# First stage: the r projection as three passes of the rounded format, its parts made by ScalarE and GpSimd

### What does this kernel compute?

```python
xs = x[None] + xx[None] * mu[:, None, None, :]
rkv = jnp.einsum('nbtd,nde->nbte', xs[:3], w_rkv)
r, k, v = rkv[0], rkv[1], rkv[2]
xw, xa, xg = xs[3], xs[4], xs[5]
w_log = -jax.nn.softplus(-(w0 + jnp.tanh(xw @ w1) @ w2)) - 0.5
decay = jnp.exp(-jnp.exp(w_log.astype(f32)))
a = jax.nn.sigmoid(a0 + (xa @ a1) @ a2)
kk = (k * k_k).reshape(B, T, H, N).astype(f32)
kk = kk / jnp.maximum(jnp.sqrt(jnp.sum(kk * kk, axis=-1, keepdims=True)), 1e-12)
k = k * (1.0 + (a - 1.0) * k_a)
...
_, y = lax.scan(_rwkv7_step, S0, seq)   # over r, decay, k, v, -kk, kk * a
```

### Which lines change?

The r projection becomes three fp32r passes, in the same places of TensorE's order. ScalarE casts the weights of the four jobs to high parts (`r_round`, into parts of the arena that other work has left, the fourth over the first) and the mix to `rxh`. GpSimd subtracts: the low parts of the weights are written over the weights in `ringA` (`r_rest`), that of the mix over the mix. Since two high parts lie where `a5` is written, VectorE now writes `a5` last of its three operations, behind r job 2.

```diff
@@ -172,6 +172,7 @@
         early_in = sem("early_in")
         kp = {n: sem("kp_" + n) for n in ["wh", "wl", "xh", "xl"]}
         k_in = [sem("k_in%d" % u) for u in range(4)]
+        rp = {n: sem("rp_" + n) for n in ["wh", "wl", "xh", "xl"]}
         const_in = sem("const_in")
         late_in = sem("late_in")
         rows_in = sem("rows_in")
@@ -460,6 +461,13 @@
             if s < 2:
                 return by_k(ringA[:, 1, 2048 * s:2048 * s + 2048])
             return by_k(vtok if s == 2 else rows[:, 3072:5120])
+
+        rxh, rxl = over("rxh", "rows", 1024, [P, KT, T]), over("rxl", "ringB", 4096, [P, KT, T])
+        rwh = [over("rwh%d" % i, "arena", a, [P, 2048]) for i, a in enumerate((10240, 18432, 16384))]
+        rwh.append(rwh[0])
+
+        def r_unit(ap, s):
+            return by_k(ap[:, (a_at["w_r"] + s // 2) % 2, :])[:, :, 256 * (s % 2):256 * (s % 2) + 256]
 
         btk = R[2].rearrange("p (j c) -> p j c", j=2)
         eN = kT_
@@ -1077,17 +1085,21 @@
                     second(NCH[w] - 1, 1, last_one=True)
 
 
-            def feature_job(a0, j0, s, xi):
-
-                a, j = a0 + s // 2, j0 + s
-                if s % 2 == 0:
-                    wait_a(a)
-                b = job_bank(j)
+            def rate_job(s):
+
+                b = job_bank(J["r"][0] + s)
                 for q in range(2):
-                    for k in range(KT):
-                        o = k * 512 + (2 * (s % 2) + q) * P
-                        last = mm(ps[:, b, q * T:(q + 1) * T], ringA[:, a % 2, o:o + P],
-                                  xi[:, k, :], start=(k == 0), stop=(k == KT - 1))
+                    o = slice(q * P, q * P + P)
+                    for i, (w, v, rdy) in enumerate(((by_k(rwh[s][:, :]), rxh, rp["wh"]),
+                                                     (r_unit(ringAl, s), rxh, rp["wl"]),
+                                                     (by_k(rwh[s][:, :]), rxl, None))):
+                        if rdy is not None:
+                            pe.wait_ge(rdy, s + 1)
+                        if i != 1:
+                            pe.wait_ge(rp["xl" if i else "xh"], 1)
+                        for k in range(KT):
+                            last = mm(ps[:, b, q * T:(q + 1) * T], w[:, k, o], v[:, k, :],
+                                      start=(i == 0 and k == 0), stop=(i == 2 and k == KT - 1))
                 last.then_inc(job_rdy, 1)
 
             def bonus_part(b, p, c, i):
@@ -1257,9 +1269,8 @@
                                   lT[i * LORA:(i + 1) * LORA, 0:T], start=True, stop=True)
                         if q:
                             last.then_inc(done, 1)
-            pe.wait_ge(xs_rdy, 10)
             for s in range(4):
-                feature_job(a_at["w_r"], J["r"][0], s, fm(MIXES[4][1]))
+                rate_job(s)
                 if s == 0:
                     key_sums()
                 if s == 1:
@@ -2032,15 +2043,26 @@
                 o = slice(4 * half, 4 * half + 4)
                 act.wait_ge(xs_rdy, half + 1)
                 nc.scalar.copy(kxh[:, o, :], fm(MIXES[3][1])[:, o, :]).then_inc(kp["xh"], 1)
+            def r_round(s, free, n):
+
+                a = a_at["w_r"] + s // 2
+                act.wait_ge(a_loaded[a % 2], 32 * (a // 2 + 1))
+                act.wait_ge(free, n)
+                nc.scalar.copy(by_k(rwh[s][:, :]), r_unit(ringA, s)).then_inc(rp["wh"], 1)
+
             for s in range(2):
                 k_round(2 + s)
                 feature_copies(J["k"][0], kT_, [s])
+            r_round(0, kp["wl"], 3)
             feature_copies(J["k"][0], kT_, [2, 3])
+            act.wait_ge(xs_rdy, 10)
+            nc.scalar.copy(rxh[:, :, :], fm(MIXES[4][1])).then_inc(rp["xh"], 1)
             act.wait_ge(wk["ang"], 1)
             A_(cs2[:, :, :, :], cs2[:, :, :, :], ACT.Sin).then_inc(wk["cs"], 1)
             j = J["lora"][0]
             job(j, lambda p: A_(lT[0:LORA, 0:T], p[0:LORA, 0:T], ACT.Tanh),
                 lambda p: nc.scalar.copy(lT[LORA:2 * LORA, 0:T], p[LORA:2 * LORA, 0:T]))
+            r_round(1, job_rdy, J["k"][0] + 4)
             job(j + 1, lambda p: A_(sigg[:, 0:T], p[:, 0:T], ACT.Sigmoid),
                 lambda p: A_(sigg[:, T:T + CH], p[:, T:T + CH], ACT.Sigmoid))
             j = J["wz"][0]
@@ -2055,6 +2077,7 @@
                               bias=col("a0", 2 * s + q))
                 last.then_inc(wk["azo"], 1)
 
+            r_round(2, job_rdy, J["lora"][0] + 2)
             act.wait_ge(wk["ksum"], 1)
             act.wait_ge(wk["clean"], 1)
             A_(kinv, ps[:, 0, 0:CH], ACT.Sqrt).then_inc(wk["kroot"], 1)
@@ -2088,6 +2111,7 @@
                                    ).then_inc(wk["nev"], 1)
 
             r_copy(0)
+            r_round(3, job_rdy, J["r"][0] + 1)
             act.wait_ge(wk["lc"], 1)
             A_(eQ, zs, ACT.Exp).then_inc(wk["exp"], 1)
             act.wait_ge(wk["k2d"], 1)
@@ -2457,6 +2481,19 @@
             G.tensor_copy(X.rearrange("p c h n -> p (c h) n"), bc(cst("unit16"), 1, 2 * H)
                           ).then_inc(wk["clean"], 1)
             pool.wait_ge(wk["clean"], 1)
+
+            def r_rest(s):
+
+                pool.wait_ge(rp["wh"], s + 1)
+                G.tensor_tensor(r_unit(ringAl, s), r_unit(ringA, s),
+                                by_k(rwh[s][:, :]).bitcast(F32), ALU.subtract).then_inc(rp["wl"], 1)
+
+            r_rest(0)
+            pool.wait_ge(rp["xh"], 1)
+            G.tensor_tensor(rxl[:, :, :], fm(MIXES[4][1]), rxh[:, :, :].bitcast(F32), ALU.subtract
+                            ).then_inc(rp["xl"], 1)
+            for s in range(1, 4):
+                r_rest(s)
             pool.wait_ge(wk["ops"], 1)
             for L in lanes:
                 last = G.memset(L["masked"], 0.0)
@@ -2971,10 +3008,12 @@
             def by_chunk(ap):
                 return ap.rearrange("p (g t) -> p g t", t=CH)
 
-            V.scalar_tensor_tensor(a5, by_chunk(kkb), -1.0, by_chunk(eQ), ALU.mult, ALU.mult)
             link(V.tensor_tensor(aT, aT, kkb, ALU.mult))
             dve.wait_ge(wk["exp"], 2)
-            V.tensor_tensor(aT, aT, eN, ALU.mult).then_inc(wk["nab"], 1)
+            V.tensor_tensor(aT, aT, eN, ALU.mult)
+            dve.wait_ge(job_rdy, J["r"][0] + 3)
+            V.scalar_tensor_tensor(a5, by_chunk(kkb), -1.0, by_chunk(eQ), ALU.mult, ALU.mult
+                                   ).then_inc(wk["nab"], 1)
 
             def odd_blocks(half):
```

### What did one profiled run look like?

How to read it: one execution, slowest core, us unless ns; L and a number is a source line. 1 busy time by engine, 2 the same in 40 slices (tenths; PEclk the granted TensorE clock), 3 DMA queues, 4 the chain that set the end, 5 groups by cost and what they waited for, 6 DMA issues and landing times.

```text
span 1343.2 us, 23639 instructions
## 1 busy us (share of the span) xinstructions
PE 1310.0 (98%) x9400; PEld 1130.5 (84%) x9400; DVE 936.9 (70%) x1637; ACT 655.5 (49%) x1008; POOL 104.6 (8%) x106
## 2 busy tenths in 40 slices
PE   7999999999999999999999998999999999999999
PEld 7887987888888988888888886888888888888887
DVE  6972456877777765877777697766666786676664
ACT  4532224644445685544445577543434568544431
POOL 0004062000000020000001020000001042000000
PEclk9999999999999999999999999999999999999999
DMA  9532113655543233555551550975531431573610
GB/s 309 162 126 84 47 66 122 224 188 187 187 160 111 93 126 123 201 189 188 188 186 63 188 189 1 340 271 190 186 135 54 165 122 67 220 282 141 235 63 32
DMA packets 113320, 208.51 MB, mean 155 GB/s; under 512 B 3920, under 2 KB 57552, under 8 KB 112720
## 3 DMA queue, kind: packets, MB, share of 16 engines
q1 hardware_dynamic: 113232, 207.28, 44.8%
HBM read 206.21 MB, written 1.05 MB: 154 GB/s over the span
## 4 chain that ended last, share of the span: by engine, by line
PE 87%; DVE 5%; ACT 5%; DMA 1%; issue 1%; POOL 0%; SPq 0%; ACTq 0%; DVEq 0%; POOLq 0%
PE ps L1047 21%; PE ps L994 19%; PE ps L899 11%; PE ps L999 10%; PE ps L1120 2%; PE ps L1089 2%; PE ps L1204 2%; PE ps L1469 2%; PE ps L1377 1%; PE ps L970 1%; ACT Ah L1915 1%; DVE Al L2721 1%; PE ps L1513 1%; DMA ringA<-in_w_k 1%; PE ps L1527 1%
## 5 line engine op out<-in xcount | busy, mean ns | idle before, releaser
L994 PE MATMUL ps<-hTx,Ah 128*128 128x512 f32 x1088 | 270.7, 391 | 0.0
L2728 DVE TENSOR_TENSOR Al<-ringA,Ah 128x2048 fp32r<-128x2048 f32 x74 | 169.3, 2288 | 97.2 <-ACT Ah L1925 97.2
L994 PEld LDWEIGHTS ps<-hTx,Ah 128*128 128x128 f32 x1088 | 199.7, 188 | 38.5
L999 PEld LDWEIGHTS ps<-hTx,Al 128*128 128x128 f32 x1152 | 156.7, 190 | 10.6
L1960 ACT COPY xn<-ps 128x512 f32<-128x512 f32 x72 | 42.3, 587 | 244.1 <-PE ps L999 236.8
L999 PE MATMUL ps<-hTx,Al 128*128 128x256 f32 x1152 | 160.7, 282 | 0.0
L1925 ACT CAST Ah<-ringA 128x2048 fp32r<-128x2048 f32 x76 | 145.7, 1916 | 13.1 <-PE ps L899 10.3
L1934 ACT CAST Bh<-ringB 128x1024 fp32r<-128x1024 f32 (+1 forms) x76 | 107.1, 1410 | 89.5 <-PE ps L1047 89.5
L899 PE MATMUL ps<-Ah,hTx 128*128 128x512 f32 (+1 forms) x576 | 136.6, 388 | 2.8 <-ACT Ah L1915 1.4
L2735 DVE TENSOR_TENSOR Bl<-ringB,Bh 128x1024 fp32r<-128x1024 f32 (+1 forms) x76 | 127.0, 1670 | 10.6 <-ACT Bh L1934 10.2
L1047 PE MATMUL ps<-Bh,hidh 128*128 128x512 f32 x416 | 129.9, 392 | 1.1 <-issue 1.1
(11 more groups left out here) (449 smaller groups left out, 2053.8 us busy)
## 6 DMA issues: line engine op xcount, KB each, us to landing
ringA<-in_ffn_w_in SPq DMA_DIRECT2D x44, 1024.0 KB, 7.5
ringA<-in_mlp_w SPq DMA_DIRECT2D x32, 1024.0 KB, 7.6
ringB<-in_mlp_w SPq DMA_DIRECT2D x32, 1024.0 KB, 6.9
ringB<-in_ffn_w_out SPq DMA_DIRECT2D x44, 512.0 KB, 4.2
ringA<-in_diff_w_in SPq DMA_DIRECT2D x12, 1024.0 KB, 6.3
ringA<-in_dsa_w_in SPq DMA_DIRECT2D x8, 1024.0 KB, 6.2
ringA<-in_w_r SPq DMA_DIRECT2D x4, 1024.0 KB, 8.1
ringA<-in_w_v SPq DMA_DIRECT2D x4, 1024.0 KB, 7.0
```

Source lines behind the costliest of these rows:

```text
L994: mm(o.rearrange("p (i t) -> p i t", i=2), w_hi, hTx[:, :, k * T:(k + 1) * T], start=(k == 0), stop=False)
L999: last = mm(o[:, T:2 * T], Al[:, half, k * T + j * P:k * T + j * P + P], hTh[:, k, :], start=False, stop=(k == KT - 1))
L2728: V.tensor_tensor(a_split(w, Al, half), a_half(w, (a_at[w] + par) % 2, half), a_split(w, Ah, half).bitcast(F32), ALU.subtract).then_inc(al ...
```

### How fast was the old version?

| | before |
|---|---|
| time, median of 3 | 1343.47 us (1342.68 to 1344.71) |
| the profiled execution's own time | 1345.18 us |
| its span | 1343.2 us, 23639 instructions |
| PE busy | 1310.0 us (98%) |
| DVE busy | 936.9 us (70%) |
| ACT busy | 655.5 us (49%) |
| POOL busy | 104.6 us (8%) |
| PE in 55.5 to 87.0 us | 31.50 us busy of 31.50, granted clock 1.00 |
| DVE in 55.5 to 87.0 us | 27.92 us busy |
| ACT in 55.5 to 87.0 us | 12.03 us busy |
| POOL in 55.5 to 87.0 us | 0.00 us busy |

### Faster or slower?

The kernel now needs 1.4% more time.

The change made the kernel slower: 1362.86 us (1361.19 to 1364.12) against 1344.09 us, a ratio of 1.0138 (95% interval 1.0125 to 1.015). The profiled execution took 1364.12 us, its span is 1362.1 us, 18.9 us more than before.

A forecast was written before the change was run, and what follows sets the result against it. TensorE was taken to bound the first stage, with VectorE nearly as full: of 5.3 us saved on TensorE, 4.0 us would be kept at block_products and move along to the end, giving 1339.5 us, range 1337.5 to 1342.8 us.

The forecast's parts named there:

- TensorE's saving: First stage, four r jobs: 5.75 us each in three passes, 23.0 us instead of 28.2, 5.3 us less on TensorE.
- What VectorE leaves of it: Up to block_products: VectorE nearly full, kinv at about 69.3 us, block_products near 82.8 instead of 86.8, gain 4.0 us.
- The new work fits otherwise: ScalarE's 1.9 us casts fall into idle time; GpSimd's five 4.5 us subtractions each end ahead of the pass reading them.
- The rival: GpSimd and VectorE slow each other, 46 to 71 us; VectorE a quarter longer gives 1346 us; over 0.2% slower: 0.06.

### Why was the prediction wrong?

The prediction was 4 us faster; the kernel became 18.8 us slower. The main cause is one: each of the five subtractions that the change gives to the idle GpSimd holds VectorE still for nearly its whole length, and VectorE's chain sets when TensorE may go on, through `kinv`, the scales of the keys, for which TensorE's `key_factors` waits. With the five cut to one element a partition (which leaves the low parts out of the result) and all else of the change kept, the kernel took 1340.68 us, against 1345.24 us for the kernel before, run along with it. The five subtractions alone thus make the changed kernel 22.2 us slower (1362.86 us against 1340.68). With five subtractions of the same size, 3.75 us each, added to the kernel before and nothing of the three-pass form, it took 1361.44 us.

Step by step:

- **TensorE's saving.** The prediction took 5.75 us for a job of three passes instead of 7.1. Measured: 5.89 us. Right within 0.14 us a job; the four jobs save 4.9 us, where the prediction had 5.3 (its own numbers, 28.2 - 23.0 us, give 5.2).
- **What VectorE leaves of it.** The prediction let `kinv` come at 69.3 us, `block_products` start at 82.8 us, and 4.0 us be gained. With the subtractions cut to one element, these came at 69.0 and 82.7 us, and 4.6 us were gained. This part, with the ScalarE casts and the move of `a5`, was sound.
- **The sentence that failed** is "The new work fits otherwise": GpSimd was priced at 4.5 us for a subtraction, with the question whether each low part would be there in time. It was, for every job: the last subtraction ended at 77.5 us, 14 us before the last two jobs began. What the subtractions take from VectorE was put at nothing in the sum, and it is 21.6 us.
- **The rival was named and under-sized.** The prediction did name, as the strongest way to the other side, that GpSimd and VectorE slow each other: a quarter of VectorE's 26 us, which makes 6.5 us and a time of 1346 us. It gave all that is slower by over 0.2% a chance of 0.06. Measured over the same operations, VectorE's stalls are 4.51 - 0.16 = 4.35 us (a cast of two elements a partition), 4.61 - 0.36 = 4.25 us (two small operations on angles), 7.53 - 3.25 = 4.28 us (eight mixes) and 13.83 - 5.16 = 8.67 us (sixteen scans), 21.6 us in all, for five subtractions of 4.54 us, 22.7 us. That is over three times the 6.5 us, and not a slowdown by some share. It is GpSimd's time, put nearly whole into VectorE's chain.

From the stalls to the time: VectorE had some 2.4 us of idle time ahead of `kinv` (two waits of 1.49 and 0.92 us), which took up a part, so `kinv` came at 87.7 us instead of 68.8, 18.9 us late. TensorE then had nothing to do for 12.5 us and came back at a lower clock. The changed kernel by stretches (us, then per engine busy us and count, granted clock, DMA share, GB/s):

```profile
52.00:62.00 10.00, 5.15 (x30) 4.60 (x32) 9.59 (x25) 7.45 (x13) 3.62 (x2) 0.66 0.61 211
...
68.00:75.30 7.30, 7.29 (x116) 6.86 (x114) 7.27 (x4) 5.21 (x6) 7.09 (x2) 1.00 0.01 3
75.30:87.80 12.50, 0.01 (x1) 0.04 (x2) 12.36 (x24) 0.76 (x1) 2.20 (x1) 0.60 0.47 168
87.80:92.00 4.20, 4.20 (x66) 4.08 (x67) 4.17 (x9) 1.15 (x1) 0.00 (x0) 0.50 0.02 4
92.00:104.60 12.60, 12.60 (x97) 12.46 (x98) 11.52 (x11) 2.97 (x3) 0.00 (x0) 0.89 0.00 1
```

The granted clock is 1.00 from 68 to 75.3 us, the 2.4 GHz level, and 0.50 from 87.8 to 92 us, the 1.2 GHz level, behind the idle stretch. So `key_factors` took 3.69 us instead of 2.01, and the last two r jobs 13.11 us instead of 11.59, the lengths with the subtractions cut, where the clock stays at 1.00: another 3.2 us. Against that run `block_products` starts 104.60 - 82.68 = 21.9 us later, which is `kinv`'s delay of 18.7 us and these 3.2. The low clock is a consequence of the stall, not a cause of its own. The clock had fallen once before, behind TensorE's idle 4.90 us ahead of the decay's second product (0.66 in the mean of 52 to 62 us), and that product took 5.63 us instead of 3.65. This cost nothing in the end, for TensorE then still stood 12.5 us waiting for `kinv`.

Two more readings tell the stall from its rivals. With only the first two subtractions whole the kernel took 1348.39 us, 7.7 us more than with none, and only the VectorE operations beside those two were long; the scans took 5.16 us. With all five on VectorE, at 2.28 us each, it took 1352.79 us: VectorE, the fuller engine, does the work itself 10 us cheaper than it lets GpSimd do it.

The trace of the kernel before already held the warning, and beside the very subtractions (tile `Al`, L2452) from which the prediction took its 4.5 us. The shorter two of the eight ran in another stage, next to VectorE's operations on two SBUF tensors. VectorE's and then GpSimd's rows of that timeline, 1091 to 1102 us:

```profile
1098.38 3.12 DVE L3230 TENSOR_TENSOR arena<-arena 128x128 f32<-128x128 f32 x1
1101.43 0.28 DVE L3231 TENSOR_TENSOR arena<-arena 128x128 f32<-128x128 f32 x1
```

```profile
1098.32 3.03 POOL L2452 TENSOR_TENSOR Al<-ringA,Ah 128x1312 fp32r<-128x1312 f32 x1 [3.12 <-ACT Ah L1915]
```

One of 128x128 takes 0.28 us when GpSimd has ended, and 3.12 us beside GpSimd's subtraction of 3.03 us: it ends at 1101.50 us, just behind the subtraction (1101.35).

The page "SBUF — State Buffer" of the Trainium skill, section "Who interferes with whom", has the rule: VectorE and GpSimd share a pair of SBUF ports by an exclusive lock, held for a whole instruction; a VectorE instruction takes it in a 2-port mode (as copies, casts and tensor_scalar can), or with two SBUF inputs against a GpSimd instruction that reads SBUF. The traces agree for the cast, the tensor_scalar, the mixes, the scans and the operation just shown: the one that met a subtraction ended 0.02 to 0.3 us behind it. Which mode the cast and the tensor_scalar ran in no trace shows.

The same section says that which of the two is issued first decides who waits. The trace agrees only in part. The first subtraction, started at 39.30 us amid mixes that stood back to back, took 8.57 us instead of 4.54: ten mixes that started after it went ahead of it. The last two subtractions started amid scans that stood back to back as well, and were let in within about 0.1 us (9.29 us for both). Why the mixes keep GpSimd out and the scans don't stays open.

About 1.1 us of the 18.9 us of span lie behind `block_products` (1362.1 - 104.60 = 1257.5 us against 1343.2 - 86.81 = 1256.4 us). That was not followed up.

### What carries over to other kernels?

An idle GpSimd is not free help for a VectorE that is nearly full: price each of its two-input operations on SBUF at up to its whole duration added to VectorE's chain, wherever VectorE works there with operations of the kinds that were held here, and compare with VectorE's own duration for the same work (here 4.54 against 2.28 us). Look in the trace for the same VectorE operation with and without GpSimd beside it, and take the maximum beside the median: a stall shows as one operation that is some microseconds long among many at the median. A saving on TensorE of 1.2 us a job is worth having only if the operands can be made by an engine that keeps nobody waiting. ScalarE's casts, 1.9 us each, were such: with them and without the subtractions `kinv` came at 69.0 us, 0.2 us later than before.

### What did the runs show of the hardware beyond that?

Not every pair keeps each other waiting. With the subtractions cut to one element, GpSimd's memset ran beside VectorE's short two-input products, and these were not held: 0.41 us for 240 elements a partition and 0.39 for 224 beside it, and 0.33 for 160 behind it, 0.02 us less for each 16. From that kernel's timeline, 38 to 100 us:

```profile
96.37 0.41 DVE L3038 TENSOR_TENSOR rows<-rows 128x240 f32<-128x240 f32 x1
97.25 0.39 DVE L3038 TENSOR_TENSOR rows<-rows 128x224 f32<-128x224 f32 x1
```

```profile
96.40 1.81 POOL L2500 MEMSET arena<- 128x2048 f32 x1 [28.31 <-DVE arena L3062]
```

In the kernel before, VectorE operations with an input in PSUM ran unchanged beside a whole subtraction of 4.54 us on GpSimd, as the second of these against the first, which came before it (timeline, 1116 to 1128 us):

```profile
1120.23 0.48 DVE L3155 TENSOR_SCALAR xn<-ps,st 128x64 f32<-128x64 f32 x2 [0.18 <-PE ps L1539]
...
1124.11 0.48 DVE L3155 TENSOR_SCALAR xn<-ps,st 128x64 f32<-128x64 f32 x2 [0.74 <-PE ps L1539]
```

```profile
1121.96 4.54 POOL L2452 TENSOR_TENSOR Al<-ringA,Ah 128x2048 fp32r<-128x2048 f32 x1 [2.62 <-ACT Ah L1915]
```
